# Prompt attention with values stationary and two heads in lockstep, outputs stored by feature

### Which function is being tuned?

```python
def _prompt_attend(q_lat, q_rope, ckv, krope):       # blocks of 128 queries
    def block(args):
        i, q_i, qr_i = args
        qpos = i * qb + jnp.arange(qb)
        s = _mla_scores(q_i, qr_i, ckv_f, kr_f)       # times SM_SCALE
        s = jnp.where((qpos[:, None] >= kpos[None, :])[None, None], s, NEG)
        p = jax.nn.softmax(s, axis=-1)
        return jnp.einsum('bhqk,bkr->bqhr', p, ckv_f)
...
    o_lat = attend(q_lat, q_rope, ckv, k_rope)
    y_mla = jnp.einsum('bshr,rhv->bshv', o_lat, w_uv).reshape(B, S, MLA_HEADS * MLA_V)
...
    y = jnp.concatenate([y_mla, y_rw], axis=-1) @ w_out
```

### Which lines change?

Two heads (a pair) go through the tiles in lockstep: a unit is one tile of one head, and the order is tile 0 of both heads, tile 1 of both, and so on. The value product of a tile is made for both heads together: values (128x64) are stationary in one column half of TensorE for each head, the turned probabilities (128 columns) move, and the output has 128 features of the pair on partitions and the tile's queries along the row. It is placed behind the turn of the next tile's first head. The inverse row sums, which were a scalar of each partition, are now needed along the row: VectorE spreads each to 64 columns, TensorE turns that by two products with the identity, and ScalarE copies the result for VectorE to multiply with. The pieces of queries and keys are made by halves of 512 tokens, so the rotary keys are loaded in 12 transfers, not 4, and one semaphore counts them together with the tables. Loops over heads are written out. Output goes to `yT` by feature, and the output projection reads it so: for prompt tiles it turns only the recurrence's half. In sample attention, the pages of the last two samples are loaded ahead of a wait and not behind it.

```diff
 # sync queue, prompt attention
-            for u in range(2):
+            for par in range(2):
                 for row in (HD, QD):
-                    sp.dma_start(kT[row:row + ROPE, u, :], lat[:ROPE, 3, :TP]).then_inc(kr_in.h, 16)
+                    for g, c in ((0, 0), (1, 0), (2, 512)):
+                        sp.dma_start(kT[row:row + ROPE, par, g, :], lat[:ROPE, 3, c:c + 512]).then_inc(consts_in.h, 16)
             before.last_stores(sp)
             first.load(sp, 1, 1)
+            load_weights(1)
             inputs.load_constants(sp)
             late.wait(sp)
...
 # TensorE
-            def pv(h, i):
-                G = h * NTP + i
-                pe.wait_ge(pt_dve.h, pt_dve.at(G + 1))
+            def pv(N):
+                p, i = N // NTP, N % NTP
+                s = N % 2
+                pe.wait_ge(pt_dve.h, pt_dve.at(2 * N + 2))
                 if i >= 4:
-                    pe.wait_ge(pt_act.h, pt_act.at(h * 4 + i - 3))
-                if not known(G, 1):
-                    pe.wait_ge(y_made.h, y_made.at(G))
+                    pe.wait_ge(pt_act.h, pt_act.at(8 * p + 2 * (i - 4) + 2))
+                pe.wait_ge(rl_made.h, rl_made.at(N + 1))
+                if N >= 2:
+                    pe.wait_ge(y_made.h, y_made.at(N - 1))
+                for par in range(2):
+                    nc.tensor.matmul(ps[head(par), 6, 256 + P * s:256 + P * s + P], rl[:, s, par, :], S.ident[:], start=True, stop=True,
+                                     tile_position=(0, HD * par), skip_group_check=True)
                 for j in range(i + 1):
-                    v = V[:, j, h * HD:(h + 1) * HD] if isinstance(h, int) else V[:, j, ds(h * HD, HD)]
-                    last = nc.tensor.matmul(ps[:, 6, i * HD:(i + 1) * HD], PT[:, i % 2, j, :], v, start=(j == 0), stop=(j == i))
+                    for par in range(2):
+                        last = nc.tensor.matmul(ps[head(par), 6, P * s:P * s + P], V[:, j, (2 * p + par) * HD:(2 * p + par + 1) * HD],
+                                                PT[:, par, j, :], start=(j == 0), stop=(j == i), tile_position=(0, HD * par),
+                                                skip_group_check=True)
                 last.then_inc(o_done.h, 1)
...
+            scores(0)
+            for G in range(NU):
+                if G + 1 < NU:
+                    scores(G + 1)
+                n = piece_at(G)
+                if n is not None:
+                    piece(n)
+                turn(G)
+                if G % 2 == 0 and G >= 2:
+                    pv(G // 2 - 1)
+            pv(NSTEP - 1)
...
 # ScalarE
+            def pt(G):
+                p, i, par = unit(G)
                 act.wait_ge(t_done.h, t_done.at(G + 1))
-                act.wait_ge(o_done.h, o_done.at(G - 1))
+                act.wait_ge(o_done.h, o_done.at(G // 2))
...
+            def scales(N):
+                act.wait_ge(o_done.h, o_done.at(N + 1))
+                if N >= 2:
+                    act.wait_ge(y_made.h, y_made.at(N - 1))
+                nc.scalar.activation(scale[:, N % 2, :], ps[:, 6, 256 + P * (N % 2):256 + P * (N % 2) + P], ACT.Copy).then_inc(scale_made.h, 1)
...
+            exps(0)
+            for G in range(NU):
+                n = piece_at(G)
+                if n is not None:
+                    copy_piece(n)
+                if G % 2 == 0 and G >= 2:
+                    scales(G // 2 - 1)
+                if G % 16 >= 8:
+                    pt(G)
+                if G + 1 < NU:
+                    exps(G + 1)
+            scales(NSTEP - 1)
...
 # VectorE
                 if t == 1:
-                    dve.wait_ge(consts_in.h, consts_in.at(48))
-                if t // 2 < 2:
-                    rope(0, 0, t // 2)
+                    dve.wait_ge(consts_in.h, consts_in.at(16 * 15))
+                if t % 4 == 1:
+                    rope(t // 2)
...
+            for G in range(NU):
+                if G + 1 < NU:
+                    maxima(G + 1)
+                n = piece_at(G)
+                if n is not None and n % 2 == 0:
+                    rope(n)
+                if G % 2 == 1:
+                    inverse(G // 2)
+                pt(G)
+                if G % 2 == 0 and G >= 2:
+                    out(G // 2 - 1)
+            out(NSTEP - 1)
...
 # sync queue, sample attention
+            for b in range(H - 2, NB):
+                I.load_pages(sp, b)
             sp.wait_ge(ql_done.h, ql_done.at(1))
             for s in finished:
                 sp.sem_clear(s.h)
-            for b in range(H - 2, NB):
-                I.load_pages(sp, b)
...
 # output projection, TensorE
-                for k in range(KD):
+                for k in range(KD // 2 if t < NTP else 0, KD):
                     last = nc.tensor.transpose(ps[:, turn_bank(t) + k // 4, (k % 4) * P:(k % 4) * P + r],
                                                y[:r, s, k * P:(k + 1) * P], S.ident[:r, :r])
```

More of the change, by code:

```diff
@@ L1788, in wait, with mla_prompt @@
             sp.wait_ge(self.prep_out[u].h, self.prep_out[u].at(16 * 4 * 4))
-        sp.wait_ge(self.sdg_out.h, self.sdg_out.at(32))
-        sp.wait_ge(self.tails_out.h, self.tails_out.at(16))
-def mla_prompt(nc, S, blk, lat, A, y_mla, inputs, sems, before, late, first):
+        sp.wait_ge(self.sdg_out.h, self.sdg_out.at(48))
+def mla_prompt(nc, S, blk, lat, A, yT, inputs, sems, before, late, first):
     QD = HD + ROPE
+    NQP = H // 2
     used = first.used
@@ L1802, in sem @@
             return Sem(nc, sems, "mp_" + name, used)
-        wv, wq, wk = first.wv, first.wq, first.wk
+        wv, wq, wk = first.wv, (first.wq, sb("wq", [P, 2, 2, P])), (first.wk, sb("wk", [P, 2, HD]))
         V = sb("V", [P, NTP, RW])
         tabs, causal = sb("tabs", [P, TP]), sb("causal", [P, P])
-        qT, kT = sb("qT", [P, 2, TP]), sb("kT", [P, 2, TP])
+        qT, kT = sb("qT", [P, 2, 3, 512]), sb("kT", [P, 2, 3, 512])
         Pb, PT = sb("Pb", [P, 2, TP]), sb("PT", [P, 2, NTP, P])
-        mx, nm, l, rl = (sb(n, [P, 4, 1]) for n in ("mx", "nm", "l", "rl"))
-        yb = sb("yb", [P, 2, NTP, HD])
+        mx, nm = sb("mx", [P, 4, 1]), sb("nm", [P, 4, 1])
+        l, rl = sb("l", [P, 4, 2]), sb("rl", [P, 2, 2, HD])
+        yb, scale = sb("yb", [P, 2, 512]), sb("scale", [P, 2, P])
         ps = ctx.enter_context(nc.psum_tensor("ps_mp", [P, 8, 512], F32))
-        wv_in, consts_in, kr_in, w_in = first.wv_in, sem("consts_in"), sem("kr_in"), first.w_in
+        wv_in, consts_in, w_in, w2_in = first.wv_in, sem("consts_in"), first.w_in, sem("w2_in")
         v_done, v_act, v_dve = sem("v_done"), sem("v_act"), sem("v_dve")
@@ L1816, in mla_prompt, with unit, piece_of, piece_at @@
         t_done, pt_dve, pt_act, o_done, y_made = sem("t_done"), sem("pt_dve"), sem("pt_act"), sem("o_done"), sem("y_made")
+        rl_made, scale_made = sem("rl_made"), sem("scale_made")
         y_out = S.attn_out
-        NPC = 4
-        def heads(eng, body, before=None):
-            for u in range(2):
[L1823 to L1832, removed]
+        NU, NSTEP = 2 * NTP * NQP, NTP * NQP
+        def unit(G):
+            return G // 16, G % 16 // 2, G % 2
+        def piece_of(n):
+            return n // 8, n % 8 // 4, n % 4 // 2, n % 2
+        def piece_at(G):
+            p, k = G // 16, G % 16
+            n = 8 * p + 4 + k
+            return n if k < 8 and n < 8 * NQP else None
+        def segment(p, half):
+            return 2 if half else p % 2
+        def head(par):
+            return slice(HD * par, HD * par + HD)
+        def cols(i):
+            return slice(i % 4 * P, i % 4 * P + P)
+        def unit_scores(par):
+            return ps[:, 2 * par:2 * par + 2, :].rearrange("p a b -> p (a b)")
         @blk.sync
@@ L1836, in _, with load_weights @@
             rope = A["c_ropeT"].rearrange("p (a t) -> p a t", a=2)
+            def load_weights(p):
+                for par in range(2):
+                    if p % 2 == 0:
+                        first.load(sp, 2 * p + par, par)
+                    else:
+                        first.load(sp, 2 * p + par, par, wq[1], wk[1], w2_in)
             before.tables_free(sp)
@@ L1846, in _, with piece @@
             inputs.load_constants(sp)
             late.wait(sp)
[L1848 to L1851, removed]
+            for m in range(H - 2):
+                sp.wait_ge(pc_done.h, pc_done.at(8 + 4 * m))
+                if m in (0, 2):
+                    load_weights(2 + m // 2)
+                inputs.load_pages(sp, m)
         @blk.tensor
         def _(pe):
[L1855 to L1864, removed]
+            def piece(n):
+                p, half, par, keys = piece_of(n)
+                if n >= 1:
+                    pe.wait_ge(pc_copied.h, pc_copied.at(n))
+                if keys:
+                    pe.wait_ge(roped.h, roped.at(n // 2 + 1))
+                elif half == 0 and p % 2 == 0:
+                    pe.wait_ge(w_in[par].h, w_in[par].at(64 * (p // 2 + 1)))
+                elif half == 0:
```

(178 more changed lines are left out.)

78 lines of the change are left out of this document (36 added, 42 removed).

### Where does the old version spend its time?

How to read it: one execution, slowest core, us unless ns; L and a number is a source line. 1 busy time by engine, 2 the same in 40 slices (tenths; PEclk the granted TensorE clock), 3 DMA queues, 4 the chain that set the end, 5 groups by cost and what they waited for, 6 DMA issues and landing times.

```text
span 2535.2 us, 52352 instructions
## 1 busy us (share of the span) xinstructions
PE 2445.7 (96%) x21424; PEld 2150.3 (85%) x21424; DVE 1395.0 (55%) x2536; ACT 962.7 (38%) x1682; POOL 266.9 (11%) x309
## 2 busy tenths in 40 slices
PE   8999999999999999999998999998999999999997
PEld 7999999988777788766756998886999999998776
DVE  6555555645435656767633455554756565564623
ACT  5333333434214746533322333433433333343411
POOL 3000000000103211000000032334200000000102
PEclk8999999999999999999999999999999999999999
DMA  4222222555406444522113021245122222274441
GB/s 138 85 69 85 69 86 85 166 191 179 138 34 194 116 120 114 144 60 65 37 39 131 26 74 64 83 170 178 58 83 74 81 77 78 96 237 157 142 136 38
DMA packets 263290, 265.79 MB, mean 105 GB/s; under 512 B 35697, under 2 KB 199618, under 8 KB 261522
## 3 DMA queue, kind: packets, MB, share of 16 engines
q1 hardware_dynamic: 218738, 223.40, 27.8%
q10 hardware_dynamic: 43104, 36.31, 4.4%
q0 software_dynamic: 1216, 2.80, 0.4%
HBM read 203.88 MB, written 58.04 MB: 103 GB/s over the span
## 4 chain that ended last, share of the span: by engine, by line
PE 87%; DVE 3%; issue 3%; ACT 3%; SPq 2%; DMA 1%; POOL 1%; ACTq 0%; POOLq 0%; DVEq 0%
PE ps_b L522 18%; PE ps_a L522 18%; PE ps_b L532 11%; PE ps_a L532 11%; PE ps_rk L2691 6%; PE ps_pj L1170 4%; PE ps_wo L3485 4%; PE ps_mp L1881 2%; PE ps_mp L1907 2%; PE ps_pj L1152 1%; PE ps_mp L1895 1%; PE ps_rk L2781 1%; PE ps_mp L1866 1%; PE ps_rk L2687 1%; PE ps_rk L2833 1%
## 5 line engine op out<-in xcount | busy, mean ns | idle before, releaser
L522 PE MATMUL ps_b<-X_b,W_b 128*128 128x272 f32 x3696 | 464.8, 289 | 4.1 <-DVE X_b L722 4.1
L522 PEld LDWEIGHTS ps_b<-X_b,W_b 128*128 128x128 f32 x3696 | 464.6, 189 | 4.4 <-DVE X_b L722 4.4
L522 PE MATMUL ps_a<-X_a,W_a 128*128 128x272 f32 x3696 | 463.8, 288 | 1.8 <-issue 0.8
L522 PEld LDWEIGHTS ps_a<-X_a,W_a 128*128 128x128 f32 x3696 | 463.2, 188 | 2.4 <-issue 1.4
L532 PE MATMUL ps_b<-W_b,X_b 128*128 128x512 f32 (+1 forms) x1188 | 270.8, 390 | 0.0
L532 PE MATMUL ps_a<-W_a,X_a 128*128 128x512 f32 (+1 forms) x1188 | 270.8, 390 | 0.0
L532 PEld LDWEIGHTS ps_b<-W_b,X_b 128*128 128x128 f32 (+1 forms) x1188 | 215.9, 182 | 54.5
L532 PEld LDWEIGHTS ps_a<-W_a,X_a 128*128 128x128 f32 (+1 forms) x1188 | 215.9, 182 | 54.5
L587 ACT ACTIVATE W_a<-wraw_a 128x512 fp32r<-128x512 f32 x154 | 96.6, 628 | 224.7 <-PE ps_a L532 125.5
L587 ACT ACTIVATE W_b<-wraw_b 128x512 fp32r<-128x512 f32 x154 | 96.4, 627 | 224.4 <-PE ps_b L532 125.3
L763 DVE TENSOR_TENSOR W_b<-wraw_b,W_b 128x512 fp32r<-128x512 f32 x154 | 110.1, 716 | 114.7 <-ACT W_b L587 114.5
(11 more groups left out here) (439 smaller groups left out, 3847.4 us busy)
## 6 DMA issues: line engine op xcount, KB each, us to landing
wraw_a<-in_ffa_w_down SPq DMA_DIRECT2D x44, 512.0 KB, 3.9
wraw_b<-in_ffb_w_down SPq DMA_DIRECT2D x44, 512.0 KB, 4.2
wraw_pj<-in_w_in SPq DMA_DIRECT2D x28, 512.0 KB, 3.8
wraw_a<-in_ffa_w_gate SPq DMA_DIRECT2D x22, 512.0 KB, 4.6
wraw_a<-in_ffa_w_up SPq DMA_DIRECT2D x22, 512.0 KB, 4.6
hidden<-G_a ACTq DMA_DIRECT2D x22, 512.0 KB, 3.2
wraw_b<-in_ffb_w_gate SPq DMA_DIRECT2D x22, 512.0 KB, 4.6
wraw_b<-in_ffb_w_up SPq DMA_DIRECT2D x22, 512.0 KB, 4.6
```

Source lines behind the costliest of these rows:

```text
L522: last = nc.tensor.matmul(ps[:, bank + p, :PIECE], W[:, n % WC, wp, k * P:(k + 1) * P], operand(i, xp)[:, k, p * PIECE:(p + 1) * PIECE], s ...
```

### How long did it take before?

| | |
|---|---|
| median of 3 runs | 2544.83 us |
| the profiled execution's time / its span | 2536.84 / 2535.2 us |
| TensorE busy, share of span | 2445.7 us, 96% |
| VectorE, ScalarE busy, share of span | 1395.0 us, 55%; 962.7 us, 38% |
| prompt attention's scores to its last product | 1059.4 to 1268.5 us |
| busy in 1163 to 1189 us (about one head): TensorE, VectorE, ScalarE | 25.17, 18.29, 10.01 of 26.00 us |
| ScalarE's copy of four turned blocks (L1969) | 0.60 us |
| turn of one row tile in the output projection (L3464), on the chain | 0.87 us |

### What was predicted before the run?

TensorE was taken to bound the kernel, nearly without a gap in the prompt attention. Tiles 14, sample pages 3 and output projection 3, minus 9 for the start, made 11 us less: about 2534 us, range 2521 to 2547.

### Did it help?

The kernel now needs 0.62% more time.

The changed kernel took 2561.77 us (median of 7 runs, 2557.93 to 2567.29), the kernel before in the same runs 2547.43 us. The ratio is 1.0062, 95% interval 1.005 to 1.0074: slower by about 16 us (the two medians alone differ by 14). The forecast was 2534 us, 11 us faster.

The account below looks back on a forecast made before the run.

Parts of the forecast that it names:

- late start of the prompt attention: Start of prompt attention: twelve key loads and the second head's weights behind them put first scores 9 us later.
- loop over the tiles: Prompt attention: a loop through ScalarE and TensorE sets the longer tiles; 49 us per pair for 53, 14 us saved.
- The product itself: Prompt attention's value products: two heads share column halves, 62 us become 33; after 7 for scales, TensorE saves about 21.
- predicted loop: Prompt attention: exponential behind value product, scale copy and block copy sets a pair's four longer tiles; exponential 1.11, turn 1.09 us.
- The strongest way to the other side: Prompt attention: ScalarE's loop a microsecond longer on 32 steps, losing 18 us, plus the start's 9; about 2566 us.
- Loading the last sample pair's pages earlier: Sample attention: page loads of the last sample pair start earlier and remove a 3.01 us wait; 3 us gained.
- Fewer turns in the output projection: Output projection, prompt tiles: half of the 0.87 us turns goes; 3 us gained.

Follow-up runs that it names:

- second trace of before: The kernel before, unedited, run again for another trace; measured 2544.31 us.

### Why was the prediction wrong?

**The main cause is the late start of the prompt attention.** VectorE's first rotation, which had waited for three tables (rotary factors and mask), now waits for the tables and twelve key loads together. The second head's weights, issued behind the key loads as before, are now needed at once. From the first value product to the first scores it took 26.5 us where it had taken 14.5. With the rotation's wait put back to the tables and the second head's weights loaded ahead of the key loads, the kernel took 2547.2 us, a ratio to the kernel before of 1.0010 where the whole change has 1.0062: 13 of the 16 us lost (the two were not tried apart). The prediction had this term and its mechanism, at 9 us. Its size fits the two waits alone: TensorE idled 6.28 us and 2.59 us, 8.9 us together. What it left out is what followed them: the granted clock fell from 1.00 to 0.57 in 1068 to 1072 us, four passes of a query piece that take 1.88 us at a clock of 1.00 took 3.60 us, and four of the values took 3.25 us for 1.97 us, 3.0 us more in all.

**The step that failed is the loop over the tiles.** The prediction held that one loop through ScalarE and TensorE would set the four longer tiles of a pair of heads: the exponential behind the value product, the new scale copy and ScalarE's copy of turned blocks. It counted 49 us per pair for 53, 14 us off in all (its rounded figures give 16). A pair took 53.3 us, and the stage grew from 208.8 to 212.8 us. The product itself did what was said: two heads share the array's column halves at 0.059 us a pass for 0.108, and value products with the new scale turns fell from 61.5 to 43.2 us in the stage, 18 us saved where 21 were forecast. The saving turned into waits. Shown waits of TensorE in the stage rose from 7.7 to 23.4 us. From start to start, turns also took 3.6 us more and scores 2.6 us more; no run shows why.

The predicted loop is there, but it binds only at the last tile of each pair: four waits of a second head's turn for its exponential, 6.6 of the 19.5 us that turns waited for exponentials. With a second set of buffers and the scale copy behind the next exponential, which cuts that loop, these four waits were gone and the stage took 206.3 us, 6.6 us less; first heads' turns still waited 13.6 us. What binds in the other tiles is the chain of a pair's first head: scores, mask and maximum on VectorE, exponential, turn. Before, each head's tile had a value product of its own for TensorE to do meanwhile; in the new order all of it stands behind the first head's turn, and between the next first head's scores and its turn only one turn and one product of scores are left once the pieces (the making of the next queries and keys) are done. At tile 6 these took 2.4 us (0.71 and 1.67), while the turn came 3.3 us after they began (1216.24 to 1219.58 us). With the maximum taken over one block of keys only, which shortens that chain and no part of the predicted loop, first heads' waits fell from 12.9 to 3.2 us and the four others stayed at 6.6 us; the stage took 203.5 us, and the kernel's ratio was 1.0028.

**The strongest way to the other side** was forecast as ScalarE's loop being a microsecond longer on 32 steps, 2566 us. The time came near it, but in part by luck and by another road: a step was 0.5 us longer than counted and not 1 (53.3 for 49 us over the 8 steps of a pair), mostly by the other chain, and the start cost 12 us and not 9.

**The small terms.** Loading the last sample pair's pages earlier was put at 3 us, the wait of 3.01 us that it removes, and the sample attention fell by 5 us (102.5 to 97.5). Here too the clock behind the wait was left out: it was 0.72 in the turns of the pages that followed and is 1.00 there after, and the wait with these turns fell from 9.3 to 5.4 us. Fewer turns in the output projection were put at 3 us; it fell by 1.4 us against one trace of before and 2.5 against another.

**The sum.** +12 for the start, +4 for the tiles, -5 for the sample attention and -1.4 to -2.5 for the output projection make about +9 us in the traces; the runs say +16 with an interval of some 3 us to each side. The rest may lie in the recurrence, for which the prediction had no term: 290.1 us in the trace after and 276.5 and 280.9 in two of before, at a granted clock of 0.96, 0.99 and 0.98. Its gaps in which TensorE waits for nothing that the profile shows (put down to issue), 11.3 us after for 5.0 and 6.6 before, also appear when the loop over heads of the kernel before is written out (11.9 us, recurrence 290.6 us), yet that kernel took 1.0002 times the time of before. Whether the recurrence costs the untraced runs anything stays open.

The Trainium skill's page "TensorE: Matmul & The Clock Gate", section "Part 3: Packing small matmuls — row/col tiling", says that matmuls which are placed on different tiles of the array run in it concurrently. The trace agrees: 24 passes for two heads took 1.41 us, 0.059 us each, where six passes that turn 128 columns each on the whole array took 0.71 us, 0.118 us each.

The Trainium skill's page "Runtime: NRT & Kernel Launch", section "Instruction fetch mechanics", says that a taken branch to code outside the pages at hand must wait for a fetch, and that kernels prefer to be unrolled where they can. Here the kernel before with its loop over heads written out measured 1.0002 (0.9986 to 1.0018), so no such gain is seen.

### What carries over to other kernels?

When two items are put in lockstep, the work that used to hide each item's latency is shared out anew: list, for each item, what the bounding engine has to do between issuing its input and needing its answer, because a saving on that engine turns into waiting where the list falls short of the chain. When semaphores are merged, check what the earliest waiter now waits for, and in which order its loads are issued. A wait of some microseconds on TensorE is to be priced with the clock that follows it: here 8.9 us of waits cost 12 us.

### What did the runs show that was not expected?

- A wait of 6.28 us and one of 2.59 us on TensorE were followed by products at a granted clock of 0.57; the start grew by 12 us though these two waits sum to 8.9 us.
- Writing out a loop that ends some 100 us earlier changed gaps in the recurrence's traces: those of TensorE put down to issue sum to 6.6 us in the second trace of before and 11.9 us with the loop written out, with the recurrence 280.9 and 290.6 us and the granted clock 0.98 and 0.96. What makes these gaps was not tried.
- A trace need not stand for the runs: with the loop of the kernel before written out, the traced execution took 2553.2 us, while the median over 10 runs was 2547.71 us (2541.86 to 2554.04).
